# Index keys by page transfers of SyncE, weights a tile at a time, branch a's prompt half inside the sample's attention

### What is the reference?

```python
mod = silu(c) @ w_ada + b_ada                      # 1024 -> 6 x 1024
h = rmsnorm(x, g_mix) * (1 + sc1) + sh1
z = h @ w_in                                       # q k v iq ik iw rq rk rv rg ga gb
a_out = attend(q, k, v, iq, ik, iw)                # index scores pick the keys, softmax over those
r_out = groupnorm(retain(rq, rk, rv)) * silu(rg)
merged = sigmoid(ga) * (a_out @ w_branch_a) + sigmoid(gb) * (r_out @ w_branch_b)
x = x + gt1 * (merged @ w_out)
h2 = rmsnorm(x, g_ffn) * (1 + sc2) + sh2
x = x + gt2 * moe(h2, w_router, w_gate_up, w_down) # 32 experts, top 4: 384 MB of weights
y = rmsnorm(x, g_final)
# the sample's index scores: cache_ik[page_table], 8 pages of 128 keys x 64 for each of 8 samples
```

### Which lines change?

Four things are done at once.

- The index keys: GpSimd's 32 indirect gathers are gone. SyncE reads each page number and issues one transfer for each of the 64 pages (64 rows of 512 B), between the issue of w_in tile 2 and that of tile 3.
- The weights w_ada, w_in, w_branch_a, w_branch_b and w_out lie in HBM one tile after another, each partition's 16 KB in one piece, where before each tile was read in rows of 2 KB.
- Branch a's prompt half is computed in pairs 1 and 2 of the sample's attention, in banks 6 and 7; the modulation tiles that stood there follow later. Its sample half stays behind the attention.
- branch_b's two tiles go to homes that come free during the attention, the last w_ada tile to one of its own, and the bias rows of the last two modulation tiles are waited for later.

```diff
-            load_z_tiles(0, 6)
+            load_z_tiles(0, 3)
+            sp.wait_ge(pr_here, 32)
+            for b in range(DB):
+                j = b % 2
+                for n in range(NPAGES):
+                    page = sp.value_load(pt[0:1, b * NPAGES + n:b * NPAGES + n + 1], min_val=0, max_val=NPOOL - 1)
+                    sp.dma_start(ikT[b // 2][64 * j:64 * j + 64, n * PAGE:(n + 1) * PAGE],
+                                 a["cache_ikT"][bass.ds(page, 1)].rearrange("a d s -> (a d) s")).then_inc(keys_here[b // 2], 16)
+            load_z_tiles(3, 6)
...
-            load_modulation(18, 5)
-            load_modulation(19, 6)
+            load_tile(18, a["w_branch_a"].rearrange("p (c n) -> p c n", c=4), wa)
             sp.wait_ge(ssc2_done, 1)
             load_keys(sp, 6)
-            load_modulation(20, 7)
-            load_tile(21, a["w_branch_a"].rearrange("(c p) n -> p c n", p=P), ring[:, 4096:8192].rearrange("p (c n) -> p c n", c=4))
+            load_modulation(19, 5)
+            for i in range(2):
+                sp.wait_ge(ssc2_done, 2 + i)
+                sp.wait_ge(spv_done, 1 + i)
+                for h in range(2):
+                    sp.dma_start(wb_homes[i][h], a["w_branch_b"][i][:, 2048 * h:2048 * (h + 1)]).then_inc(side_here[i], 16)
+            load_modulation(20, 6)
+            sp.wait_ge(sa_tr, PAIRS)
+            sp.dma_start(w_last, in_tile("w_ada", 11)).then_inc(side_here[2], 16)
+            load_modulation(21, 7)
             load_modulation(22, 8)
...
-            pool.wait_ge(irow_done, 2)
-            pool.wait_ge(h_done, 2)
-            rows = a["cache_ik"].rearrange("n d s -> (n d) s")
-            for i in range(PAIRS):
-                for n in range(NPAGES):
-                    at = DB + i * NPAGES + n
-                    nc.gpsimd.indirect_dma_start(ikT[i][:, n * PAGE:(n + 1) * PAGE], None, rows,
-                                                 bass.IndirectOffsetOnAxis(ap=irow[:, at:at + 1], axis=0)).then_inc(gathered[i], 16)
...
+            def branch_a_prompt(i):
+
+                if i:
+                    pe.wait_ge(ya_done, 1)
+                else:
+                    pe.wait_ge(*tile_here(18))
+                for k in range(4):
+                    w = wa[:, k, i * BANK:(i + 1) * BANK]
+                    nc.tensor.matmul(bank(6), aT3[:, k, 0:P], w, start=k == 0, stop=k == 3)
+                    last = nc.tensor.matmul(bank(7), aT3[:, k, P:SEQ], w, start=k == 0, stop=k == 3)
+                last.then_inc(ya_mm, 1)
...
-                modulation_tile(17 + i, 3)
+                if i in (0, PAIRS - 1):
+                    modulation_tile(17 + 2 * (i // 3), 3)
+                else:
+                    branch_a_prompt(i - 1)
...
-            project(wt_a[:, :, 0:BANK], 0, BANK, aT3, 4, ya_mm)
-            project(wt_a[:, :, BANK:D], 3, BANK, aT3, 4)
-            modulation_tile(22, 6)
+            branch_a_sample()
+            modulation_tile(20, 6)
             for i in range(2):
-                pe.wait_ge(side_here[i], 32)
-                pe.wait_ge(ya_done, i + 1)
+                pe.wait_ge(side_here[i], 48)
+                if i == 0:
+                    pe.wait_ge(ya_done, 3)
                 project(wb[i], 3 * i, BANK, rT, KT, yb_mm)
-                if i == 0:
-                    modulation_tile(23, 7)
-            for i in range(2):
-                pe.wait_ge(partb_done, 5 + i)
-                modulation_tile(24 + i, 6 + i)
+                modulation_tile(21 + 2 * i, 7)
+                pe.wait_ge(partb_done, 3 + 2 * i)
+                modulation_tile(22 + 2 * i, 6)
+                pe.wait_ge(partb_done, 4 + 2 * i)
+            modulation_tile(25, 7)
...
-        "w_ada": v["w_ada"][0], "b_ada": v["b_ada"],
+        "w_ada": tiles(v["w_ada"][0]), "b_ada": v["b_ada"],
```

More of the change, by code:

```diff
@@ L113, in constants @@
     t["pmod"] = r[:, None] % 16
-    t["pmod64"] = r[:, None] % 64
     t["rowsel"] = r[:, None] % NE == np.arange(NE)[None, :]
@@ L164, in kern @@
         cols, mods = sb("cols", 6 * KT + KT), sb("mods", 2 * KT * (1 + DB))
-        prow, irow = sb("prow", DB + PAIRS * NPAGES, I32), sb("irow", DB + PAIRS * NPAGES, U32)
+        prow, irow = sb("prow", DB, I32), sb("irow", DB, U32)
         ps = ctx.enter_context(nc.psum_tensor("ps", [P, 8 * BANK], F32))
@@ L182, in kern @@
         wm = wt + [x.rearrange("p (k n) -> p k n", k=KT) for x in beside[0:2]]
-        wz = [beside[2].rearrange("p (k n) -> p k n", k=KT)] + [wt[i % 2] for i in range(1, NZT)]
+        wz = [(ring[:, 4096 * (i % 2):4096 * (i % 2 + 1)] if i else beside[2])[:, 0:KT * ZT[i][1]].rearrange("p (k n) -> p k n", k=KT)
+              for i in range(NZT)]
         def scr(at, n):
@@ L219, in kern @@
         mx, nm, rs = st[:, 48:56], st[:, 56:64], st[:, 64:72]
-        prow_f = scr(9444, DB + PAIRS * NPAGES)
+        prow_f = scr(9444, DB)
         partB = [xr[:, 512 * i:512 * i + 512] for i in range(6)] + [z3[:, 0, CIQ:CIK], z3[:, 1, CIQ:CIK]]
@@ L237, in kern @@
         dec_p = [z3[:, t, CIQ:CIK].rearrange("p (h n) -> p h n", h=4) for t in range(2)]
-        wb = [scr(8192 + 4096 * i, 4096).rearrange("p (k n) -> p k n", k=KT) for i in range(2)]
+        wb_homes = ((z3[:, 1, CRQ:CRG], z3[:, 2, CRQ:CRG]), (scr(5332, 2048), scr(11476, 2048)))
+        wb = [[home[k // 4][:, BANK * (k % 4):BANK * (k % 4 + 1)] for k in range(KT)] for home in wb_homes]
+        w_last = scr(0, 4096).rearrange("p (k n) -> p k n", k=KT)
+        wa = ring[:, 0:4096].rearrange("p (c n) -> p c n", c=4)
         gt1p, a2p = z3[:, 0, 1352:2376], z3[:, 0, 2376:3400]
@@ L325, in kern, with slot, in_tile @@
         yf_done, mul_done, fin_step = sem("yf_done"), sem("mul_done"), sem("fin_step")
+        def slot(n):
+            return (n + (20 <= n < 26)) % 2
         def tile_here(n):
-            return w_here[n % 2], 16 * (n // 2 - (1 - n % 2))
-        w_ada = a["w_ada"].rearrange("(k p) n -> p k n", p=P)
-        w_in = a["w_in"].rearrange("(k p) n -> p k n", p=P)
+            if n == 25:
+                return side_here[2], 32
+            return w_here[slot(n)], 16 * (n // 2 - (1 - n % 2) if n < 20 else (n + 1) // 2 - 2 * (n % 2) if n < 25 else 2 * n - 41)
+        def in_tile(name, s):
+            return a[name][s].rearrange("p (k n) -> p k n", k=KT)
         def load_keys(q, b, first=0, last=NPAGES):
@@ L347, in _ @@
                 s = (2, 0, 3, 1)[i]
-                sp.dma_start(wm[i], w_ada[:, :, s * BANK:(s + 1) * BANK]).then_inc(w_here[i] if i < 2 else side_here[i - 2], 16)
+                sp.dma_start(wm[i], in_tile("w_ada", s)).then_inc(w_here[i] if i < 2 else side_here[i - 2], 16)
             def load_z_tiles(first, last):
@@ L354, in load_z_tiles @@
                         sp.wait_ge(tile_done, i + 3 if i >= 3 else 3 - i)
-                    sp.dma_start(wz[i][:, :, 0:w], w_in[:, :, c0:c0 + w]).then_inc(w_here[i % 2] if i else side_here[2], 16)
+                    sp.dma_start(wz[i], a["w_in"][:, KT * c0:KT * (c0 + w)].rearrange("p (k n) -> p k n", k=KT)).then_inc(w_here[i % 2] if i else side_here[2], 16)
             def load_tile(n, src, dst=None):
                 sp.wait_ge(tile_done, n - 1)
-                sp.dma_start(wt[n % 2] if dst is None else dst, src).then_inc(w_here[n % 2], 16)
+                sp.dma_start(wt[slot(n)] if dst is None else dst, src).then_inc(w_here[slot(n)], 16)
             def load_modulation(n, i):
-                load_tile(n, w_ada[:, :, i * BANK:(i + 1) * BANK])
+                load_tile(n, in_tile("w_ada", i))
             def load_bias_rows(first, last):
@@ L367, in load_bias_rows @@
                     sp.wait_ge(partb_done, i + 1)
-                    sp.dma_start(partB[i][9:10, :], a["b_ada"][:, (4 + i) * BANK:(5 + i) * BANK]).then_inc(b2_here, 16)
-            load_z_tiles(0, 6)
+                    sp.dma_start(partB[i][9:10, :], a["b_ada"][:, (4 + i) * BANK:(5 + i) * BANK]).then_inc(b2_here if i < 6 else g_here, 16)
+            load_z_tiles(0, 3)
[7 more added lines that the diff above has]
+            load_z_tiles(3, 6)
             sp.wait_ge(qk_roped, 1)
@@ L388, in _ @@
                              a["state"][b].rearrange("h d v -> d h v")).then_inc(st_here, 16)
-            sp.wait_ge(pr_here, 32)
             load_z_tiles(10, 11)
@@ L410, in _ @@
                              state[64 * (b % 2):64 * (b % 2) + 64, b // 2, :, :]).then_inc(st_out[b // 4], 16)
-            load_modulation(18, 5)
-            load_modulation(19, 6)
+            load_tile(18, a["w_branch_a"].rearrange("p (c n) -> p c n", c=4), wa)
             sp.wait_ge(ssc2_done, 1)
             load_keys(sp, 6)
-            load_modulation(20, 7)
-            load_tile(21, a["w_branch_a"].rearrange("(c p) n -> p c n", p=P), ring[:, 4096:8192].rearrange("p (c n) -> p c n", c=4))
-            load_modulation(22, 8)
[L418 to L421, removed]
-            for i in range(2):
```

(111 more changed lines are left out.)

### What does the profiler show before the change?

The page is one execution under the profiler, slowest core; times in us unless marked ns, Lnnn a source line. Parts: engine busy times, 40 slices in busy tenths (PEclk is TensorE's granted clock), DMA queues, the critical chain, the costliest instruction groups (busy, mean ns, idle before and its releaser), DMA issues.

```text
span 1497.9 us, 16627 instructions
## 1 busy us (share of the span) xinstructions
PE 1401.6 (94%) x6475; PEld 568.2 (38%) x6475; DVE 454.3 (30%) x982; ACT 219.8 (15%) x400; POOL 102.9 (7%) x95
## 2 busy tenths in 40 slices
PE   5999999997999599999999999999999999999994
PEld 2544556553434343333333333333333333333331
DVE  4133895753121332122122113112211221121124
ACT  2011222022002211111111101101111111111011
POOL 0711500140000200000000000000000000000000
PEclk8999999999999789999999999999999999999997
DMA  9423264259739069999999999999999999999991
GB/s 362 164 72 117 95 161 144 95 156 349 249 122 357 18 264 424 428 427 427 429 429 428 429 428 428 430 427 429 429 427 429 428 429 428 427 430 428 428 424 42
DMA packets 83645, 488.20 MB, mean 326 GB/s; under 512 B 7722, under 2 KB 26474, under 8 KB 58898
## 3 DMA queue, kind: packets, MB, share of 16 engines
q1 hardware_dynamic: 79696, 479.99, 78.7%
q0 software_dynamic: 2176, 6.29, 1.2%
q10 hardware_dynamic: 1730, 1.33, 0.3%
HBM read 483.48 MB, written 4.08 MB: 325 GB/s over the span
## 4 chain that ended last, share of the span: by engine, by line
DMA 36%; PE 34%; DVE 2%; ACT 1%; issue 1%; POOL 0%; POOLq 0%; DVEq 0%; SPq 0%; ACTq 0%
DMA ring<-in_w_gate_up 36%; PE ps L1409 15%; PE ps L1450 5%; PE ps L883 2%; PE ps L884 2%; PE ps L1356 2%; PE ps L1387 1%; PE ps L887 1%; PE ps L1294 1%; PE ps L1402 1%; PE ps L1311 1%; PE ps L1317 0%; PE ps L1432 0%; PE ps L1364 0%; PE ps L1391 0%
## 5 line engine op out<-in xcount | busy, mean ns | idle before, releaser
L1409 PE MATMUL ps<-ring,z 128*64 128x512 f32 x2048 | 451.3, 595 | 21.1 <-DMA ring<-in_w_gate_up 21.1
L1409 PEld LDWEIGHTS ps<-ring,z 128*64 128x64 f32 x2048 | 142.2, 137 | 328.0 <-issue 277.7
L1450 PE MATMUL ps<-ring,z 128*64 128x512 f32 x1024 | 226.4, 595 | 0.0
L1979 DVE TENSOR_SCALAR actT<-ps 128x512 f32<-128x512 f32 x32 | 22.1, 691 | 648.0 <-PE ps L1409 648.0
L1450 PEld LDWEIGHTS ps<-ring,z 128*64 128x64 f32 x1024 | 72.1, 137 | 150.5 <-issue 146.2
L904 PE MATMUL ps<-ring,actT 128*128 128x512 f32 (+1 forms) x208 | 106.2, 592 | 1.4 <-DMA ring<-in_w_in 1.4
L905 PE MATMUL ps<-ring,actT 128*128 128x512 f32 (+1 forms) x208 | 104.5, 584 | 0.0
L1356 PE MATMUL ps<-z,actT 128*64 128x512 f32 x384 | 88.6, 596 | 1.3 <-DVE actT L1931 1.3
L1387 PE MATMUL ps<-z,aT 128*128 128x512 f32 x128 | 67.5, 630 | 1.7 <-ACT z L816 1.2
L1952 DVE TENSOR_TENSOR z<-z,ps 128x512 f32<-128x512 f32 x64 | 44.0, 687 | 63.0 <-PE ps L1387 63.0
L804 ACT ACTIVATE actT<-actT 128x512 f32<-128x512 f32 x32 | 20.1, 627 | 259.7 <-DVE actT L1979 259.7
(11 more groups left out here) (318 smaller groups left out, 1249.5 us busy)
## 6 DMA issues: line engine op xcount, KB each, us to landing
ring<-in_w_gate_up SPq DMA_DIRECT2D x128, 2048.0 KB, 23.4
ring<-in_w_down SPq DMA_DIRECT2D x64, 2048.0 KB, 20.6
ring<-in_w_in SPq DMA_DIRECT2D x12, 2048.0 KB, 8.2
ring<-in_w_ada SPq DMA_DIRECT2D x11, 2048.0 KB, 13.5
ring<-in_w_branch_b SPq DMA_DIRECT2D x2, 2048.0 KB, 11.6
ring<-in_w_out SPq DMA_DIRECT2D x2, 2048.0 KB, 9.2
z<-in_cache_kT SPq DMA_DIRECT2D x40, 64.0 KB, 1.9
z<-in_w_ada SPq DMA_DIRECT2D x1, 2048.0 KB, 21.5
```

The source lines that it names most:

```text
L1409: done = nc.tensor.matmul(bank(q // 2)[64 * (q % 2):64 * (q % 2) + 64, :], lhs, ring3[k // 2][:, (k % 2) * 2048 + q * BANK:(k % 2) * 2048 ...
L1450: done = nc.tensor.matmul(bank(2)[64 * q:64 * q + 64, :], lhs, ring3[4 + k // 4][:, (k % 4) * D + q * BANK:(k % 4) * D + (q + 1) * BANK], ...
```

### How fast was the old version?

| | before |
|---|---|
| time, median of 3 runs | 1500.39 us (1496.94 to 1503.43) |
| the profiled execution | 1499.7 us, span 1497.9 us |
| TensorE matmul busy | 1401.6 us (94%) |
| VectorE, ScalarE, GpSimd busy | 454.3, 219.8, 102.9 us |
| DMA | 488.20 MB, mean 326 GB/s |

### Did it help?

New time over old: 1.0091, so slower.

The changed kernel takes 1514.79 us (median of 8 runs, 1513.43 to 1516.36) against 1500.9 us before: a ratio of 1.0091, 95% interval 1.0077 to 1.0104. It is slower by 13.9 us. The forecast was 1495 us.

What follows compares the result with a forecast made beforehand. From about 560 us the weight stream at 427 GB/s sets the pace; ahead of it TensorE is busy nearly throughout. Terms -3 - 7 - 1 + 6 = -5 us took 1500 to 1495 us, 1484 to 1508 in 8 of 10 cases.

Steps and rivals of the forecast that it cites:

- 6 us of loss: Ahead of the attention: about 5 us of waiting for w_in tile 3 and 1 us for a lower clock behind it.
- 11 us of gain: Before the expert stream: 3 us at the start, 7 us in the sample's attention, 1 us for the copy of bank 3.
- the wait for w_in tile 3: TensorE would want the tile at 90 us, but it lands at 95 us, behind 64 page transfers: about 5 us lost.
- The start of the page transfers: SyncE's page transfers can start at about 22 us, once the tile slots are free, and end at about 89 us.
- The issue of one page: On SyncE, 1.08 us each, as for 16 key pages in 17.36 us; about 67 us for 64.
- The tile's landing: w_in tile 3, issued only after the pages end at about 89 us, takes some 6 us to land: 95 us.
- a lower clock: Behind the wait for w_in tile 3, a lower clock costs 1 us.
- The strongest way to the other side: Page issues held up, 1.3 us each; tile 3 comes 20 us late, attention still waits: about 1510 us; slower overall given 0.16.
- The start: First 37 us: contiguous tiles land about 12 MB at nearly 427 GB/s instead of 362, worth about 3 us.
- The attention: Sample's attention: branch_a, alone and in long rows, replaces the tile waited for 7.2 us; 7 of 8.5 us won.
- bank 3: Fewer waits for the copy of bank 3 win 1 us.
- The exchange of branch a's prompt half for two modulation tiles: In the attention it costs more than the modulation displaced, and the same amount leaves the stretch behind: nothing net.

### Why was the prediction wrong?

The prediction set 6 us of loss against 11 us of gain and came to 1495 us. Measured are about 30 us of loss and 16 us of gain, and 1514.79 us. The step that failed is the wait for w_in tile 3, put at 5 us; it was 28.0 us.

**The main cause.** SyncE issues in program order, and 64 page transfers stand ahead of w_in tile 3. It is busy with them from 31.1 to 111.2 us, TensorE is done with all that it can do without tile 3 at 90.8 us and waits 28.0 us, and behind the wait its first matmuls take twice as long, 2.08 us a pair instead of 1.02. With GpSimd's gathers back in place of the page transfers the kernel took 1484.71 us, 30.1 us less. With all 64 pages kept on SyncE and tile 3 issued after 32 of them it took 1487.8 us. With the page transfers alone added to the kernel before it took 1534.5 us, 34 us more.

**The loss was seen, and mis-sized by a factor of five.** The prediction named this mechanism and forecast a wait of 5 us, with tile 3 there at 95 us; it came at 118.8 us. Three terms of it were too small:

- The start of the page transfers was put at 22 us, once the tile slots are free; it was 31.1 us. The second w_in tile has to wait until TensorE has done two modulation tiles, and with large rows beside it the 28 KB transfer of bias and norm columns (`cols`), which counts on the semaphore that TensorE waits for first, ended that wait only at 18.3 us instead of 9.9. So the slots came free at 29.2 instead of 21.3 us. The prediction took the time of the slots from the old trace, while it let the change move the transfers that set it. That is 9 us. Even for the old layout 22 us was too early: there the slots are free, but SyncE is at the issue of the first three w_in tiles until 32.2 us, as its timeline in the kernel before shows (start us, us), and with the page transfers alone put into that kernel they began at 33.0 us.

```profile
15.67 16.52 SPq L355 DMA_DIRECT2D ring<-in_w_in  x3
```

- The issue of one page was put at 1.08 us, the pace of key pages in the same kind of loop; it was 1.25 us. In 64 pages that is 11 us: 80 us, where 64 x 1.08 is 69 and the prediction wrote about 67. The instructions of SyncE in the changed kernel, for an index page and then for a key page (least, median and longest, ns), show where most of it is:

```profile
L385 SPq TENSOR_LOAD <-pt x64: 262/265/477, 30.2 to 110.0; - x64
...
L386 SPq DMA_DIRECT2D z<-in_cache_ikT x64: 477/477/652, 31.1 to 110.7; - x64
...
L346 SPq TENSOR_LOAD <-pt x56: 262/268/465, 263.7 to 375.3; - x56
...
L347 SPq DMA_DIRECT2D z<-in_cache_kT x40: 337/338/368, 264.7 to 376.0; - x40
```

  Reading the page number costs the same; the transfer's own instruction takes 477 ns instead of 338, although the index page is half as large (64 rows of 512 B against 128). 0.14 of the 0.17 us lie there.
- The tile's landing was put at 6 us; it took 7.6 (issued at 111.2, used at 118.8).

A wait is the time at which the tile comes less the time at which TensorE wants it. 9 us of a later start, 13 of a longer issue (80 against the 67 written) and 1.6 of landing bring the tile 24 us later than the forecast 95 us. TensorE wanted it at 90.8 us, about the 90 forecast, so all of that went into the wait, and 5 us became 28. The stretch behind the wait, up to the attention, took 2.1 us more, against the 1 us forecast for a lower clock: the granted clock was 0.57 in the wait, close to the lower of its two levels (1.2 and 2.4 GHz), and 0.64 from 118 to 125 us, where the first pair of matmuls took 2.08 instead of 1.02 us.

**The strongest way to the other side was half right.** The prediction gave it as 1510 us, with 1.3 us for one page, a tile 20 us late, and an attention that still waits. The pace of 1.25 us is nearly that, and the tile came later still. The rest did not happen: in the changed kernel the page issues were not held up behind the queued tiles, of which each w_in tile ahead of them was issued in 0.5 us or less (in the kernel before with the pages alone they were, by up to 5.69 us for one tile), and the attention did not wait. By the prediction's own terms that way also comes to about 1518 us and not 1510: 1500, less 3 for the start, plus 20 for the wait and 1 for the clock, with nothing won in the attention. That 1510 lies only 5 us from the 1514.79 measured is luck: a wait that was longer than 20 us and an attention that won instead of waiting nearly cancel.

**The start.** The prediction gave the contiguous tiles 3 us, as what is won when 12 MB come at nearly 427 instead of 362 GB/s; from these figures it would be 5 us (33.1 less 28.1). The layout put alone into the kernel before brought the first matmul of the attention from 334.2 to 331.3 us, 2.9 us, so the size was right and the way to it another: that it fits is luck. TensorE reaches the first w_in tile hardly sooner, at 36.68 us in the changed kernel and 37.05 before. In the changed kernel it begins its work at 18.3 instead of 9.9 us and then runs without gaps, at a granted clock of 1.00 instead of 0.86 from 0 to 37 us. In the kernel before, the short waits between the modulation tiles went with 3.64 us for such a tile instead of 1.92, and with the first pair of w_in matmuls at 2.07 instead of 1.1 us. The layout alone brought the first w_in matmul 1.2 us forward, from 37.05 to 35.84 us; most of the other 1.7 us lie in the first matmuls of that tile.

**The attention.** The prediction counted 7 of 8.5 us for the tile that TensorE had waited 7.2 us for, and 1 us for bank 3. From the transposes ahead of the attention to the work behind branch b the changed kernel takes 102.2 us instead of 112.7, 10.5 us less. With the layout alone this wait fell to 3.1 us and the stretch to 107.3 us, so about half of what is won here is the layout's. The prediction named both causes, the place and the long rows, without a share for either. One term it lacked: in the kernel before, the spread of the modulation rows behind branch b waited 3.2 us for the last bias rows (the line below), 3.1 us with the layout alone. In the changed kernel, which asks for the last two of these rows only at the router, this wait is gone. The waits for the copy of bank 3 fell from 1.9 us (three) to 0.6 us (one), as forecast, while two new ones of 1.2 us each, for copies of later modulation tiles, came up behind the attention.

```profile
PE ps L1294 <- DMA z<-in_b_ada: 3.2, 1, 3.2
```

The exchange of branch a's prompt half for two modulation tiles moved work without adding any, as forecast: TensorE's matmuls are 6475 in both kernels, busy for 1395.9 against 1401.6 us.

The DMA page of the Trainium skill ("DMA: Bandwidth & Descriptors", section "Issuing engines are not separate DMA queues") says that initiating transfers on several engines saves only "the time on the sequencer it takes to initiate the DMA, which is usually small relative to the DMA itself". This case is not the usual one: reading a page number and issuing the page took 1.25 us of SyncE for 32 KB that landed 2.1 us after issue, and 64 of them made up 80 us in which the DMA engines were idle for the most part (busy share 0.17 from 37 to 92 us). The measurement decides: here the time that SyncE takes to issue was the price.

### What carries over to other kernels?

When many small transfers are put on a queue that also issues the large ones, count the issue time of all of them (here 1.25 us for each page number read and page issued) and ask what stands next in that queue and when it is wanted. If they have slack, interleave them with the large issues instead of putting them ahead: here one moved line was worth 27 us. When a wait is forecast as the time of arrival less the time of need, and the forecast is already a wait, every error in the arrival goes into it in full. So the start of the long term has to be followed through the change as well, and not be read from the old trace; and a queue can still be busy after the slot that it waits for is free.

### What did the runs show that was not expected?

- Larger rows can delay a small transfer beside them: TensorE's wait for the 28 KB `cols` transfer grew from 9.9 us to 18.2 us with the layout alone. In the changed kernel it moved the slots, and with them the start of the page transfers. At the start it may cost something too: with the layout alone the first w_in tile landed 29.6 us after its issue at 3.2 us, thus at 32.8 us, and TensorE, at work without a gap from 18.15 us, reached it only at 35.84 us. What an earlier `cols` would win was not tried, nor what delays it.
- Issue time of a large tile went with its rows while other tiles were under way: at the start of the kernel 5 to 7 us for four of the six tiles of 2 MB in rows of 2 KB, at most 0.5 us for each of the six in rows of 16 KB. It is not the rows alone: over all 13 w_in tiles of the kernel before, the median in rows of 2 KB is 0.38 us. The rate from 18 to 37 us went from 385 to 422 GB/s with the layout alone, by these windows of the kernel before and of the kernel with the layout:

```profile
18.00:37.00 19.00, 13.83 (x80) 6.22 (x80) 10.20 (x22) 2.37 (x4) 0.00 (x0) 0.73 1.05 385
```

```profile
18.00:37.00 19.00, 18.85 (x115) 10.38 (x116) 11.74 (x26) 2.86 (x5) 0.00 (x0) 1.00 1.00 422
```

- A page of half the bytes took longer to issue, 477 ns against 338. Why was not tried; the index page goes to 64 partitions and the key page to 128.
- The spans of the profiled executions differ by 17.6 us and the medians by 13.9; the profiled execution of the changed kernel was 2.6 us above its median. The +1.4 us behind the router is within that and is not explained.
